# The last pair of experts with an end of its own: early add, row halves into PSUM, layer norm from PSUM

### What is the reference?

```python
def layer_norm(x, g, b):
    xf = x.astype(jnp.float32)
    mu = jnp.mean(xf, axis=-1, keepdims=True)
    var = jnp.mean(jnp.square(xf - mu), axis=-1, keepdims=True)
    return ((xf - mu) * lax.rsqrt(var + LN_EPS)).astype(x.dtype) * g + b
...
    gates, idx = lax.top_k(jnp.swapaxes(affinity, 1, 2), cap)
    xe = jax.vmap(lambda xb, ib: xb[ib])(x, idx)
    hid = jax.nn.silu(jnp.einsum('becd,edf->becf', xe, w_gate)) * \
        jnp.einsum('becd,edf->becf', xe, w_up)
    ye = jnp.einsum('becf,efd->becd', hid, w_down) * gates[..., None].astype(x.dtype)
    scatter = lambda ib, yb: jnp.zeros((S, D), yb.dtype).at[ib.reshape(-1)].add(yb.reshape(-1, D))
    return jax.vmap(scatter)(idx, ye)
...
        x = layer_norm(DN_ALPHA * x + expert_choice_moe(x, w_router[l], w_exp_gate[l],
                                                        w_exp_up[l], w_exp_down[l]),
                       ln3_g[l], ln3_b[l])
```

### Which lines change?

The pairs 0 to 6 stay as they were; pair 7 is written out with an end of its own. Its even expert is scattered during the odd expert's first four chunks: a scatter matrix of its own (`last_scat[0]`, turned on TensorE from gated picks doubled over both row halves), two matmuls of 64 rows for each token tile, added to `y_acc` by VectorE. Then identity matmuls put `y_acc` into eight PSUM banks (`start_tile`): tile 0 after the odd expert's sixth chunk, tiles 1 and 2 behind the two transposes of the hidden rows, half of tile 3 behind the second copy of them, its other half before the last scatter. The odd expert's result is copied once (128 rows by 512) and scattered onto these sums with two matmuls of 64 rows for each tile. The layer norm reads the sums in PSUM: VectorE does tiles 0 and 2 whole, ScalarE the statistics of tiles 1 and 3; GpSimd multiplies tile 1 by the gain and adds no bias any more. PSUM is allocated as four pairs of banks instead of eight single ones. The diff, without the declarations of buffers and semaphores and the sync engine's stores (in the order 0, 2, 1, 3, each waiting for `normed`):

```diff
@@ -94,8 +94,11 @@
 MQ_GROUPS = 4
 MO_GROUPS = MH
 
-STAT_TILES, SCALED_TILES = 3, 2
 MIX = 3 + 8
+LAST = PAIRS - 1
+TILE_BANKS = (3, 0, 1, 2)
+SUM_TILES = (1, 3)
+STORE_ORDER = (0, 2, 1, 3)
 
 
 def build(nc, x, mem, w_in, na_rpb, conv_w, w_mix_out, ln1_g, ln1_b, w_mem_q, w_mem_k, w_mem_v, w_mem_out,
...
-                    nc.gpsimd.tensor_scalar(var_eps, row_sq(n - 2 * TT), 1.0 / D, EPS, ALU.mult, ALU.add).then_inc(var_ready, 1)
                 pool.wait_ge(var_ready, n + 1)
                 nc.gpsimd.tensor_tensor(rstd(n % TT), var_eps, neg_half, ALU.pow).then_inc(rstd_ready, 1)
 
-            def add_b(t):
-                pool.wait_ge(scaled, t + 1)
-                y = y_acc[:, t, :]
-                nc.gpsimd.tensor_tensor(y, y, ln[:, 1, :], ALU.add).then_inc(shifted, 1)
+            def last_inverse_std(n):
+                t = STORE_ORDER[n]
+                if t in SUM_TILES:
+                    pool.wait_ge(summed, 3 * SUM_TILES.index(t) + 3)
+                    nc.gpsimd.tensor_scalar(last_var(t), row_sq(t), 1.0 / D, EPS, ALU.mult, ALU.add).then_inc(var_summed, 1)
+                    pool.wait_ge(var_summed, SUM_TILES.index(t) + 1)
+                else:
+                    pool.wait_ge(var_ready, 2 * TT + t // 2 + 1)
+                nc.gpsimd.tensor_tensor(rstd(t), last_var(t), neg_half, ALU.pow).then_inc(last_rstd[t], 1)
 
             for g in POOL_GROUPS:
                 raw, hi, lo = out_group(g)
                 pool.wait_ge(out_hi, g + 1)
                 nc.gpsimd.tensor_tensor(lo, raw, hi.bitcast(F32), ALU.subtract).then_inc(out_lo_pool, 1)
-            for n in range(3 * TT):
-                if n == 2 * TT:
-                    pool.wait_ge(exp_used, EXTRA + 1)
-                    for a in range(2):
-                        nc.gpsimd.tensor_scalar(y_acc[:, 2 * a:2 * a + 2, :], res[:, 2 * a:2 * a + 2, :], ALPHA, None,
-                                                ALU.mult).then_inc(y_started, 1)
-                if n == 3 * TT - 1:
-                    for t in range(SCALED_TILES):
-                        add_b(t)
+            for n in range(2 * TT):
                 inverse_std(n)
                 for g in range(2 * n, min(2 * n + 2, MQ_GROUPS)):
                     k = slice(2 * g, 2 * g + 2)
...
@@ -409,6 +415,18 @@
                         pool.wait_ge(mo_hi_split, h + 1)
                         nc.gpsimd.tensor_tensor(mo_w[1][:, h, :], pre_chunk(CH_MO)[:, h, :],
                                                 mo_w[0][:, h, :].bitcast(F32), ALU.subtract).then_inc(mo_lo_split, 1)
+
+            pool.wait_ge(exp_used, EXTRA + 1)
+            for a in range(2):
+                nc.gpsimd.tensor_scalar(y_acc[:, 2 * a:2 * a + 2, :], res[:, 2 * a:2 * a + 2, :], ALPHA, None,
+                                        ALU.mult).then_inc(y_started, 1)
+            last_inverse_std(0)
+            last_inverse_std(2)
+            last_inverse_std(1)
+            pool.wait_ge(scaled, 1)
+            y = y_acc[:, SUM_TILES[0], :]
+            nc.gpsimd.tensor_tensor(y, y, ln[:, 0, :], ALU.mult).then_inc(gained_pool, 1)
+            last_inverse_std(3)
 
         @block.scalar
         def _(act):
...
@@ -604,7 +622,7 @@
             nc.scalar.activation(aff, aff, ACT.Exp).then_inc(lexped, 1)
 
 
-            with act.Fori(0, PAIRS) as i:
+            def experts(i, last=False):
                 for e in range(2):
                     for g in range(2):
                         act.wait_ge(exp_used, i * CPP + (CPE * e + 4 * g + 3))
...
@@ -614,24 +632,30 @@
                         nc.scalar.activation(hidT, bank[4][:, :].rearrange("p (s n) -> p s n", s=4), ACT.Copy)\
                             .then_inc(hidT_kept, 1)
                     act.wait_ge(exp_used, i * CPP + CPE * (e + 1))
+                    if last:
+                        nc.scalar.activation(last_y[e], bank[5][:, :], ACT.Copy).then_inc(last_ye, 1)
+                        continue
                     for n in range(2):
                         nc.scalar.activation(ye[64 * e:64 * e + 64, 512 * n:512 * n + 512],
                                              bank[5][64 * n:64 * n + 64, :], ACT.Copy).then_inc(ye_kept, 1)
 
-            for t in range(STAT_TILES):
-                act.wait_ge(mix_kept, PAIRS * MIX + 1 - 2 * (TT - 1 - t))
-                if t:
-                    act.wait_ge(summed, 3 * t)
-                nc.scalar.activation(junk, y_acc[:, t, :], ACT.Copy, accum_out=row_sum).then_inc(summed, 1)
-                act.wait_ge(summed, 3 * t + 1)
-                nc.scalar.activation(minus_mean(t), row_sum, ACT.Copy, scale=-1.0 / D).then_inc(summed, 1)
-                act.wait_ge(summed, 3 * t + 2)
-                nc.scalar.activation(junk, y_acc[:, t, :], ACT.Square, bias=minus_mean(t), accum_out=row_sq(t))\
-                    .then_inc(summed, 1)
-            for t in range(SCALED_TILES):
-                act.wait_ge(gained, 2 * TT + t + 1)
-                act.wait_ge(rstd_ready, 2 * TT + t + 1)
-                nc.scalar.activation(y_acc[:, t, :], y_acc[:, t, :], ACT.Copy, scale=rstd(t)).then_inc(scaled, 1)
+            with act.Fori(0, LAST) as i:
+                experts(i)
+            experts(LAST, last=True)
+
+            for n, t in enumerate(SUM_TILES):
+                act.wait_ge(tile_done, t + 1)
+                if n:
+                    act.wait_ge(summed, 3 * n)
+                nc.scalar.activation(junk, tile_psum(t), ACT.Copy, scale=-1.0 / D, accum_out=minus_mean(t)).then_inc(summed, 1)
+                act.wait_ge(summed, 3 * n + 1)
+                nc.scalar.activation(junk, tile_psum(t), ACT.Square, bias=minus_mean(t), accum_out=row_sq(t))\
+                    .then_inc(summed, 2)
+                if n == 0:
+                    nc.scalar.activation(y_acc[:, t, :], tile_psum(t), ACT.Identity, bias=minus_mean(t)).then_inc(centred, 1)
+                    act.wait_ge(centred, 1)
+                    act.wait_ge(last_rstd[t], 1)
+                    nc.scalar.activation(y_acc[:, t, :], y_acc[:, t, :], ACT.Copy, scale=rstd(t)).then_inc(scaled, 1)
 
 
         @block.tensor
...
@@ -909,14 +933,32 @@
                 else:
                     pe.wait_ge(exp_in[exp_slot(j, first)], i * (16 * CPP // SLOTS) + 16 * ((j - EXTRA - EXTRAS) // SLOTS + 2))
 
-            def pair(i, first):
+            def turn_scat(e):
+                pe.wait_ge(picked, PAIRS + e)
+                for t in range(TT):
+                    mm = nc.tensor.transpose(pv[e][:, P * t:P * t + P], pick_g[:, t].rearrange("p e n -> p (e n)"), ident)
+                mm.then_inc(scat_turned, 1)
+
+            def last_scatter(e, t, to, start):
+                for n in range(2):
+                    h = slice(64 * n, 64 * n + 64)
+                    mm = nc.tensor.matmul(to[n], last_scat[e][h, t, :], last_y[e][h, :], start=start, stop=True)
+                return mm
+
+            def start_tile(t, halves=(0, 1)):
+
+                for n in halves:
+                    nc.tensor.matmul(two[TILE_BANKS[t]][:, n, :], ident, y_acc[:, t, 512 * n:512 * n + 512],
+                                     start=True, stop=False)
+
+            def pair(i, first=False, last=False):
                 pe.wait_ge(half_picked, i + 1)
 
                 pe.wait_ge(mix_kept, i * MIX + 1)
                 gather(0, 4)
                 gather(4, 5)
                 for e in range(2):
-                    if e:
+                    if e and not last:
                         pe.wait_ge(picked, i + 1)
                         for t in range(TT):
                             mm = nc.tensor.transpose(pv[0][:, P * t:P * t + P], pick_g[:, t].rearrange("p e n -> p (e n)"),
...
@@ -941,14 +983,32 @@
                                                           xeT[:, kk, 64 * e:64 * e + 64],
                                                           exp_rhs(j, first, k, c), start=kk == 0, stop=kk == KT - 1)
                             mm.then_inc(exp_used, 1)
-                    if e:
+                            if last and j == 2:
+                                turn_scat(0)
+                            if last and j == 6:
+                                turn_scat(1)
+                            if last and e and g == 0:
+                                if n == 0:
+                                    pe.wait_ge(last_ye, 1)
+                                    pe.wait_ge(scat_kept, 2)
+                                else:
+                                    pe.wait_ge(last_kept, 2 * n)
+                                last_scatter(0, n, pv, start=True).then_inc(last_mixed, 1)
+                            if last and j == CPE + 5:
+                                pe.wait_ge(last_kept, 2 * TT)
+                                start_tile(0)
+                    if e and not last:
                         pe.wait_ge(ye_kept, i * 4 + 2)
                     for g in range(2):
                         pe.wait_ge(hid_ready, i * 4 + (2 * e + g + 1))
```

(136 more changed lines are left out.)

### What did one profiled run look like?

How to read it: one execution, slowest core, us unless ns; L and a number is a source line. 1 busy time by engine, 2 the same in 40 slices (tenths; PEclk the granted TensorE clock), 3 DMA queues, 4 the chain that set the end, 5 groups by cost and what they waited for, 6 DMA issues and landing times.

```text
span 1311.9 us, 13711 instructions
## 1 busy us (share of the span) xinstructions
PE 1162.6 (89%) x5680; PEld 593.1 (45%) x5680; DVE 291.4 (22%) x472; ACT 196.1 (15%) x366; POOL 123.6 (9%) x60
## 2 busy tenths in 40 slices
PE   7999988998869989999979988997898899789874
PEld 6786876897743333334324322432332243234221
DVE  2014587745640020011002000200200020020005
ACT  4333434124100010010000001000000000010003
POOL 3412233511102100000000000000000000000003
PEclk9999999999769999999999999999999999999998
DMA  9513112047549999999999999999999999999992
GB/s 318 140 65 129 64 65 97 1 193 288 195 157 409 425 427 427 428 428 429 428 429 426 430 428 427 429 428 429 426 430 429 427 429 428 429 426 430 430 425 109
DMA packets 50908, 438.03 MB, mean 334 GB/s; under 512 B 6575, under 2 KB 11966, under 8 KB 25406
## 3 DMA queue, kind: packets, MB, share of 16 engines
q1 hardware_dynamic: 45760, 432.09, 79.0%
q10 hardware_dynamic: 5118, 5.52, 1.7%
HBM read 435.50 MB, written 2.11 MB: 334 GB/s over the span
## 4 chain that ended last, share of the span: by engine, by line
PE 71%; DMA 16%; DVE 6%; ACT 3%; issue 1%; POOL 1%; POOLq 0%; SPq 0%; DVEq 0%; ACTq 0%
PE bank L940 24%; DMA ring<-in_w_exp 16%; PE bank L962 16%; PE bank L899 5%; PE bank L972 4%; PE bank L663 3%; PE bank L668 3%; PE bank L665 3%; PE bank L652 2%; PE bank L644 1%; ACT yt L614 1%; PE bank L949 1%; PE bank L725 1%; PE bank L774 1%; PE bank L776 1%
## 5 line engine op out<-in xcount | busy, mean ns | idle before, releaser
L940 PE MATMUL bank<-ring,yt 128*64 128x512 f32 x2048 | 452.5, 595 | 43.3 <-DMA ring<-in_w_exp 43.3
L940 PEld LDWEIGHTS bank<-ring,yt 128*64 128x64 f32 x2048 | 142.9, 137 | 335.3 <-issue 256.3
L962 PE MATMUL bank<-ring,yt 128*64 128x512 f32 x992 | 221.0, 596 | 29.4 <-ACT yt L614 22.5
L962 PEld LDWEIGHTS bank<-ring,yt 128*64 128x64 f32 x992 | 72.2, 137 | 158.3 <-issue 121.4
L1229 DVE TENSOR_TENSOR work<-bank,work 128x512 f32<-128x512 f32 x32 | 22.1, 692 | 444.9 <-PE bank L940 444.9
L611 ACT ACTIVATE work<-bank 128x512 f32<-128x512 f32 x32 | 19.1, 597 | 550.9 <-PE bank L940 550.9
L379 POOL TENSOR_SCALAR stat<-stat 128x1 f32<-128x1 f32 x3 | 1.7, 554 | 867.1 <-ACT work L629 867.1
L1235 DVE TENSOR_TENSOR xT<-bank,xT 128x512 f32<-128x512 f32 x64 | 44.3, 692 | 165.3 <-PE bank L972 165.3
L899 PE MATMUL bank<-yt,res 128*128 128x128 f32 x512 | 63.7, 285 | 13.3 <-DVE yt L1215 13.3
L899 PEld LDWEIGHTS bank<-yt,res 128*128 128x128 f32 x512 | 60.7, 198 | 25.6 <-DVE xT L1235 17.7
L372 POOL TENSOR_TENSOR piece<-ring,piece 128x1024 fp32r<-128x1024 f32 x24 | 58.2, 2430 | 146.3 <-ACT piece L447 146.3
(11 more groups left out here) (147 smaller groups left out, 962.2 us busy)
## 6 DMA issues: line engine op xcount, KB each, us to landing
ring<-in_w_exp SPq DMA_DIRECT2D x182, 2048.0 KB, 30.2
ring<-in_w_exp SPq DMA_DIRECT2D x16, 1024.0 KB, 32.9
ring<-in_w_in SPq DMA_DIRECT2D x5, 2048.0 KB, 8.8
ring<-in_w_mix_out SPq DMA_DIRECT2D x2, 2048.0 KB, 7.6
res<-in_x SPq DMA_DIRECT2D x4, 512.0 KB, 5.2
ring<-in_w_in SPq DMA_DIRECT2D x4, 512.0 KB, 8.6
ring<-in_w_mem_k SPq DMA_DIRECT2D x1, 2048.0 KB, 8.9
ring<-in_w_mem_v SPq DMA_DIRECT2D x1, 2048.0 KB, 8.7
```

The source lines that it names most:

```text
L940: mm = nc.tensor.matmul(bank[2 * g + n % 2][64 * c:64 * c + 64, :], xeT[:, kk, 64 * e:64 * e + 64], exp_rhs(j, first, k, c), start=kk == 0 ...
L962: mm = nc.tensor.matmul(bank[5][64 * n:64 * n + 64, :], hidT[:, s, 64 * c:64 * c + 64], exp_rhs(j, first, s, n), start=(g, c, s) == (0, 0, ...
```

### How fast was the old version?

| what | value |
|---|---|
| median of 3 runs | 1312.36 us (1312.35 to 1313.83) |
| the profiled execution | 1313.94 us |
| its span in the trace | 1311.9 us |
| TensorE (PE) matmul busy, whole span | 1162.6 us (89%) |
| VectorE (DVE), ScalarE (ACT), GpSimd (POOL) busy | 291.4, 196.1, 123.6 us |
| HBM read | 435.50 MB |
| DMA busy share, 1165 to 1250 us | 1.01 (429 GB/s) |
| DMA busy share, 1287 to 1312 us | 0.21 (84 GB/s) |
| last down matmul ends | 1286.76 us |
| last scatter matmul ends | 1295.23 us |

### Did it help?

The edit hardly moved the run time (-0.25%).

The changed kernel takes 1309.41 us (median of 8 runs, 1308.75 to 1310.93) against 1312.67 us (8 runs) for the kernel before. The ratio is 0.9975 with a 95% interval of 0.9966 to 0.9984: faster by about 3.3 us, and the interval does not reach 1. The profiled execution took 1310.93 us with a span of 1308.7 us, 3.2 us less than the span before.

What follows compares the result with a forecast made beforehand. The weight stream sets the pace up to its last chunk, then VectorE bounds the tail: down matmuls end near 1288.6 us (1.8 later), the span near 1308, about 3.8 earlier; predicted 1308.6 us, range 1306.0 to 1311.8.

Steps and rivals of the forecast that it cites:

- The gain in the tail: Behind the last down matmul: the 25.1 us tail shrinks, VectorE bounds it, and the span ends near 1308 us.
- The identity matmuls: Before the last down matmuls: three (2.6 us) where TensorE waited 0.75 us, so the down matmuls end 1.8 us later.
- The early add is covered by the waits for weights: Ahead of the tail: transposes 0.7, even expert 3.4 and identity matmuls 1.7 us fit into TensorE's 7.4 us of waits.
- that the weight stream stays where it was: Up to the last weight chunk the stream sets the pace; down matmuls end near 1288.6 us, only 1.8 later.
- GpSimd's multiply holds VectorE: In the norm: GpSimd's multiply (about 2.4 us) makes tile 2's scaling take 3.28 instead of 1.28 us.
- the norm's other small terms: In the norm: statistics to scaling 4.3 us a tile; tile 3's multiply, tile 1's bias add, tile 3's scaling 3.8 us.
- the rival: At the scatter and norm: serial row halves and GpSimd holding VectorE, 2 us each time, give about 1316 us; slower 0.09.

### Why was the prediction right in its direction and size, and which step missed?

Main cause: the last pair's end behind the last down matmul shrank from 25.1 to 18.6 us, and 3.3 of these 6.5 us were given back ahead of it: 1.8 for identity matmuls on the critical path and about 1.5 ahead of them, of which 1.4 because weights landed late. The spans say the same: 1311.9 to 1308.7 us. The forecast was 1308.6 us, 3.8 less than before; 1309.41 was measured, with a ratio of 0.9975. That it came so near is in part luck: the forecast had no term for the late weights, and a tail 0.8 us shorter than forecast made up for half of them.

- *The gain in the tail, right.* The forecast had VectorE's norm as the bound of the new tail and 19.4 us for it, from 1288.6 to 1308 us; it took 18.6. With the old norm put back behind the new scatter the kernel took 1313.13 us, as long as the one before (ratio 1.0000), and the tail 21.6 us: about 3.0 us of the gain come from the norm's new division over the engines and 3.5 from the scatter into PSUM. The scatter alone thus just paid for what was given back; the new norm alone was not run.
- *The identity matmuls, right.* Three of them stand where TensorE had waited only 0.75 us, and 1.8 us was forecast. With those of tiles 2 and 3 left out, the stretch from the second down chunk to the end of the last took 12.1 us instead of 13.9, and the kernel 1308.27 us (ratio 0.9963).
- *The early add is covered by the waits for weights, right.* TensorE's waits in its gate and up chunks fell from 7.4 to 2.1 us, and it still waited for the weights of the chunks around the early add's end. The row halves run together nearly as assumed: two matmuls of 64 rows by 512 take 1.06 to 1.13 us a tile, where 0.86 was forecast.
- *The step that failed: that the weight stream stays where it was.* The forecast let the down matmuls end at 1288.6 us; they ended at 1290.06, because the weights landed 1.4 us later. The pair had become new code: four more packets of instructions, 16 KB each, were fetched while the weights streamed. With the last pair only written out and its work unchanged, the odd expert's sixth weight chunk was used at 1256.65 instead of 1255.10 us, with TensorE waiting for it in both kernels, and the kernel took 1314.94 us (ratio 1.0008, interval 0.9999 to 1.0017). The chunk's parts on the 16 engines had landed within 2.5 us of each other; after the packets they took 3.75 in the changed kernel and 4.19 in this run. The delay repeats: in all five kernels with the pair written out that chunk starts 1.3 to 1.6 us later, counted from the pair before, and where a packet came 4.3 us later, the lag behind it did too. A packet of code lasts about 1.1 us by its record, and a chunk is used when its slowest part has landed. The Trainium skill says of code in "Runtime: NRT & Kernel Launch", section "Instruction fetch mechanics", that the sequencer fetches it by a DMA queue of its own in blocks of 16 KiB, at a cost that is mostly hidden. The packets agree with that; the cost wasn't hidden here, since the stream had no idle time to give (DMA share 1.01 from 1165 to 1250 us before the change).
- *GpSimd's multiply holds VectorE, right in kind.* Tile 2's scaling was to take 3.3 us instead of 1.28; it took 2.79, and 1.28 with the multiply left out, where the tail was 1.2 us shorter and the kernel took 1307.96 us (ratio 0.9960). The 0.5 us that it was better, and the norm's other small terms, made up for part of the late weights.

Of the rival, that row halves run one after another and GpSimd holds VectorE two or three times, the first didn't happen, and the second happened once at length.

### What carries over to other kernels?

Writing out a loop's last turn isn't free when a stream of weights sets the pace: its code is fetched by DMA too, two of the four packets here set some parts of the stream back, and each chunk waits for its slowest part; that was 1.4 us of the 6.5 that the new end gained. Look at the instruction packets in the DMA part of a profile, and at how long TensorE waits for the same chunk in both kernels, before a delay is put down to the engine that was given more work. Work moved ahead of the end is free only where the rows show a wait of that length at that very place: the early add went into 7.4 us of waits, while three identity matmuls met 0.75 us and cost 1.8.

### What did the runs show of the hardware?

- 64 KB of code (four packets) put 1.3 to 1.6 us on a stream of 430 GB/s, about ten times what their bytes would take at that rate (0.15 us, an estimate from these two figures). A packet lasts about 1.1 us by its record; behind two of the four the 16 parts of a chunk land further apart, and the lag stays until the end of the stream. That each packet goes over a single one of the 16 engines fits the marks, but no row names the engine, and why the other two packets cost nothing stays open.
- In the norm's rows VectorE and GpSimd held each other up only where VectorE's operation reads two tensors from SBUF. Beside the multiply that reads one of them from PSUM (1.27 us), GpSimd's power took 0.57; beside the scaling from SBUF (1.28 us) GpSimd's small operation (L396) took 1.00 us instead of 0.19, and VectorE's scaling took 2.79 us where GpSimd's multiply had started first. The Trainium skill's "SBUF — State Buffer", section "SBUF: two separate sides", says that the shared port pair is an exclusive lock for the whole instruction, also for a VectorE operation with two SBUF inputs against a GpSimd operation that reads SBUF; these rows agree. One row doesn't: before the change a power of GpSimd started 0.03 us behind VectorE's first gain multiply from SBUF and still took its usual 0.55 us.
